# Nine ring slots for the weights in place of eight, three upper parts in place of four, and a split that runs two quarters ahead in two parts

### What is the reference?

```python
proj = rmsnorm(x) @ w_in            # 2048 x about 19,500: q, k, v, gates of two branches
o_a, s_a = chunked_gated_linear_attention(q_a, k_a, v_a, log_g, s_gla)
o_b, s_b = chunked_gated_linear_attention(q_b, k_b, i_b, log_f, s_hg)
merged = sigmoid(m_a) * (o_a @ w_branch_a) + sigmoid(m_b) * (o_b @ w_branch_b)
x = x + merged @ w_out
hid = square(relu(rmsnorm(x) @ w_up))      # 2048 x 8192
x = x + hid @ w_down                       # 8192 x 2048
```

### Which lines change?

The ring has nine slots and the upper parts have three buffers. The split of a quarter is emitted two turns ahead, so that the one of quarter 3 is no longer done ahead of the loop. Each split is two instructions of 1024 columns on either engine, and VectorE starts on the first half once ScalarE has written it. TensorE still waits for the whole quarter. The last three quarters, which are split in four parts, and the one that is fetched early keep their form.

```diff
-RAW_N, PART_N, ACC_N = 8, 4, 3
-
-AHEAD = 3
+RAW_N, PART_N, ACC_N = 9, 3, 3
+
+AHEAD = 2
...
                     for m, cols in enumerate(PIECES):
                         ins = act.activation(w_hi[:, i % PART_N, cols], early[m], ACT.Copy)
-                    ins.then_inc(hi_made, 1)
+                    ins.then_inc(hi_made, 2)
                     return
                 raw_there(act, i)
-                act.activation(w_hi[:, i % PART_N, :], raw_of(i), ACT.Copy).then_inc(hi_made, 1)
+                for cols in FIRST_PIECES:
+                    act.activation(w_hi[:, i % PART_N, cols], raw_of(i)[:, cols], ACT.Copy).then_inc(hi_made, 1)
...
             evac(0, 0, 0)
-            split(3)
...
-                dve.wait_ge(hi_made, i + 1 - FIRST)
                 if i == EARLY:
+                    dve.wait_ge(hi_made, 2 * (i - FIRST) + 2)
...
-                dve.tensor_tensor(lo_of(i), raw_of(i), w_hi[:, i % PART_N, :].bitcast(F32),
-                                  ALU.subtract).then_inc(lo_made, 1)
+                for m, cols in enumerate(FIRST_PIECES):
+                    dve.wait_ge(hi_made, 2 * (i - FIRST) + m + 1)
+                    ins = dve.tensor_tensor(lo_of(i)[:, cols], raw_of(i)[:, cols],
+                                            w_hi[:, i % PART_N, cols].bitcast(F32), ALU.subtract)
+                ins.then_inc(lo_made, 1)
...
             x_fold(3)
-            split(3)
```

### What does the profiler show before the change?

How to read it: one execution, slowest core, us unless ns; L and a number is a source line. 1 busy time by engine, 2 the same in 40 slices (tenths; PEclk the granted TensorE clock), 3 DMA queues, 4 the chain that set the end, 5 groups by cost and what they waited for, 6 DMA issues and landing times.

```text
span 1157.1 us, 15776 instructions; the slowest of 8 cores (1151.7 to 1157.1 us)
## 1 busy us (share of the span) xinstructions
PE 1027.2 (89%) x6306; PEld 795.2 (69%) x6306; DVE 900.3 (78%) x921; ACT 762.9 (66%) x732; POOL 120.2 (10%) x154
## 2 busy tenths in 40 slices
PE   9999999999999999999999989778776777686775
PEld 8888978888888888988898856455444444354453
DVE  5779567766789699689689799787777778777776
ACT  6697576657665676666566677676666676666664
POOL 1004111200031031211211100000000000000000
PEclk9999999999999999999999999999999999988988
DMA  9999798988899799799799899999999999999994
GB/s 277 317 310 295 220 278 282 293 260 270 281 290 337 245 318 327 251 286 309 251 285 303 260 329 337 335 338 344 332 344 343 331 342 344 334 319 341 332 340 144
DMA packets 52313, 349.26 MB, mean 302 GB/s; under 512 B 6146, under 2 KB 6547, under 8 KB 12048
## 3 DMA queue, kind: packets, MB, share of 16 engines
q1 hardware_dynamic: 49248, 338.24, 89.7%
q0 software_dynamic: 2992, 10.01, 2.6%
HBM read 341.61 MB, written 6.62 MB: 301 GB/s over the span
## 4 chain that ended last, share of the span: by engine, by line
PE 48%; DMA 26%; DVE 13%; ACT 6%; issue 4%; POOL 2%; SPq 1%; DVEq 0%; ACTq 0%
DMA raw<-weights 26%; PE acc L762 9%; PE acc L763 8%; DVE w_lo L1243 8%; PE acc L739 7%; PE acc L740 7%; PE acc L741 7%; ACT w_hi L983 5%; PE outs L714 3%; PE scored L714 3%; PE sums L714 2%; POOL tots L645 1%; POOL k L636 1%; DVE hid_t L1352 0%; PE folded L774 0%
## 5 line engine op out<-in xcount | busy, mean ns | idle before, releaser
L1243 DVE TENSOR_TENSOR w_lo<-raw,w_hi 128x2048 fp32r<-128x2048 f32 x314 | 721.8, 2307 | 200.3 <-ACT w_hi L983 197.8
L983 ACT ACTIVATE w_hi<-raw 128x2048 fp32r<-128x2048 f32 x314 | 597.2, 1910 | 145.0 <-DMA raw<-weights 111.8
L739 PE MATMUL acc<-a_parts,w_hi 128*128 128x264 f32 x880 | 254.7, 289 | 3.1 <-DVE w_lo L1243 3.0
L740 PE MATMUL acc<-a_parts,w_hi 128*128 128x264 f32 x880 | 249.5, 284 | 0.0
L741 PE MATMUL acc<-a_parts,w_lo 128*128 128x264 f32 x880 | 249.2, 283 | 0.0
L762 PE MATMUL acc<-w_hi,own_h 128*80 128x512 f32 x416 | 170.2, 409 | 9.6 <-DVE w_lo L1243 6.4
L762 PE MATMUL acc<-w_hi,own_a 128*80 128x512 f32 x320 | 131.0, 410 | 52.7 <-DVE w_lo L1243 49.6
L739 PEld LDWEIGHTS acc<-a_parts,w_hi 128*128 128x128 f32 x880 | 165.8, 188 | 8.0 <-DVE w_lo L1243 6.1
L740 PEld LDWEIGHTS acc<-a_parts,w_hi 128*128 128x128 f32 x880 | 165.9, 189 | 1.6 <-issue 1.0
L741 PEld LDWEIGHTS acc<-a_parts,w_lo 128*128 128x128 f32 x880 | 165.1, 188 | 0.0
L763 PE MATMUL acc<-w_lo,own_h 128*80 128x512 f32 x416 | 164.1, 395 | 0.0
(11 more groups left out here) (233 smaller groups left out, 1002.6 us busy)
## 6 DMA issues: line engine op xcount, KB each, us to landing
raw<-weights SPq DMA_DIRECT2D x314, 1024.0 KB, 11.4
raw<-weights SPq DMA_DIRECT2D x12, 256.0 KB, 14.6
work<-x_t SPq DMA_DIRECT2D x4, 528.0 KB, 9.1
raw<-weights SPq DMA_DIRECT2D x4, 512.0 KB, 12.7
st<-state_gla POOLq DMA_DIRECT2D x4, 512.0 KB, 9.0
gla_prompt<-ps POOLq DMA_DIRECT2D x8, 256.0 KB, 5.5
gla_sample<-st POOLq DMA_DIRECT2D x4, 512.0 KB, 9.1
st<-state_hgrn POOLq DMA_DIRECT2D x4, 256.0 KB, 7.7
```

Source lines behind the costliest of these rows:

```text
L739: pe.matmul(sums, hi[:, cols], a_hi[:, kt, :], start=kt == 0, stop=False)
L740: pe.matmul(sums, hi[:, cols], a_lo[:, kt, :], start=False, stop=False)
L983: act.activation(w_hi[:, i % PART_N, :], raw_of(i), ACT.Copy).then_inc(hi_made, 1)
L1243: dve.tensor_tensor(lo_of(i), raw_of(i), w_hi[:, i % PART_N, :].bitcast(F32), ALU.subtract).then_inc(lo_made, 1)
```

### How fast was the old version?

| what | before |
|---|---|
| time, median of 3 runs | 1157.46 us (1155.81 to 1238.29) |
| profiled execution, time | 1158.88 us |
| profiled execution, span of the slowest core | 1157.1 us |
| TensorE matmul busy | 1027.2 us (89%) |
| VectorE busy | 900.3 us (78%) |
| ScalarE busy | 762.9 us (66%) |
| VectorE splits of 2048 columns | 314, 721.8 us |
| ScalarE splits of 2048 columns | 314, 597.2 us |
| DMA, mean over the span | 302 GB/s |

### What happened to the run time?

The edit cost 1.5% of the run time.

The kernel became slower: 1175.37 us as the median, against 1157.67 us for the kernel before on the same chip. The ratio is 1.0153, with a 95% interval of 1.0139 to 1.0167, or 17.7 us. In some executions the cores of one die or of both ran disturbed at a lower granted clock; the ratios leave these out, and for two kernels further down (lead of two with four upper parts) the times of the two other executions are told in place of a median. The profiled execution took 1172.6 us; the span of its slowest core is 1170.8 us, 13.7 us more than the 1157.1 us of before. So the two traces lie 4 us closer together than the two medians.

The account below looks back on a forecast made before the run. The prediction took TensorE as the limit up to about 690 us, then the stream of weights. Waits growing some 6 us less 3 us for the ninth slot gave +3 us: 1160 us, range 1148 to 1178 us.

Parts of the forecast that it names:

- the ninth slot: At the switch to the second part: one more quarter fetched, 1.05 MB at 339 GB/s, wins about 3.1 us.
- the sign: Whole kernel: slightly slower, +6 - 3 = +3 us; chance 0.11 for slower by over 2%, 0.85 for within 2%.
- the waits behind small stages: Up to about 690 us: with two quarters ready, not three, TensorE's 7.4 us of waits grow by some 6 us.
- What bounds each part: TensorE is the limit up to about 690 us, busy 198.39 of 200 us; then the weight stream at 339 GB/s.
- Longer work: First part, some 170 quarters: splits in two parts take about 28 us more of VectorE and 34 us of ScalarE.
- handing a quarter over sooner: Wins at most the 7.4 us of TensorE's split waits in the first part; does not speed the stream in the second.

### Why the direction was right and the size too small

The forecast was 1160 us, some 3 us slower; the kernel became 17.7 us slower. The main cause is the shorter lead, splits two quarters ahead in place of three: alone, with whole splits, it took the kernel to 1221.4 us, 64.5 us more. Cutting the splits in two gave back 43.5 us of that (1177.8 us with eight slots), and the ninth slot another 2.5 us (1175.4 us).

The forecast had the sign right by the waits behind small stages, which did grow. That the time still fell inside its range of 1148 to 1178 us is in part luck: behind the last token quarter the short lead costs another 27 us with whole splits, and halves save 30 us there. Neither was in its sum, and the two nearly cancel.

**What bounds each part.** The prediction had TensorE as the limit up to about 690 us and the stream of weights behind it. That holds for the kernel before. It was also taken to hold for the changed one, and there the second part is different: between 740 and 1000 us ScalarE never waits for a DMA any more, and waits for TensorE and VectorE instead. Its waits there (total, times, longest), first the longest of the kernel before, then those of the profile after (w_hi is the split, z reads out a finished sum of TensorE, a_parts is a small stage):

```profile
ACT w_hi L983 <- DMA raw<-weights: 68.1, 64, 2.0
```

```profile
ACT z L1038 <- PE acc L763: 36.6, 14, 2.7
ACT z L1038 <- PE folded L714: 14.6, 6, 4.1
ACT a_parts L1069 <- DVEq L1449: 13.5, 13, 1.1
```

and, in the profile after, from 1020 to 1160 us:

```profile
ACT w_hi L984 <- DMA raw<-weights: 37.3, 31, 2.1
```

TensorE enters the second part about 28 us late (its last product of the second branch's projection starts at 731.2 us against 703.4) and finds quarters that have long landed. With halves the engines hand one on every 3.10 us in the up projection (198.2 us for 64), against 3.17 us before, when the stream set the pace. So TensorE works off the landed quarters until the stream is the limit again, and the lag shrinks to 14 us at the end. That is about how far the stream itself is behind there: a quarter that landed at 832.5 us before lands at 846.9 us, and the last whole quarter at 1150.4 us against 1135.5.

**Longer work.** The prediction set 28 us more of VectorE and 34 us more of ScalarE against the change in the first part, from the durations of halves and wholes. The halves keep the two engines busy for 23 and 25 us more over the whole kernel, and for 12.5 and 13.9 us more from 30 to 700 us when they are the only change, under half of that, since the records of halves that follow each other overlap. Alone, with the old lead, they took the kernel to 1154.8 us, 0.14% less than before. That work goes into time in which both engines had been waiting; it is no term of the sum.

**The waits behind small stages.** The mechanism was right: with two split quarters ready in place of three, TensorE waits for splits that stand behind bursts of small stages. This is the term that was mis-sized: the waits from 30 to 700 us were to grow by some 6 us from 7.4 us, a figure that no row had given, and they grew by 16.4 us, to 23.8 us. Three of 2.9 us stand behind the chain that takes the root of a norm; the chain runs from 417.55 to 424.7 us and the split behind it to 427.0 us, while TensorE's ready quarters last to 424.2 us. When only those splits were emitted ahead of the chains, in a kernel with a lead of two, halves, eight slots and four upper parts, the three waits went away and it took 1168.5 us in place of 1175.6 us by the means. So the chains are shown to be a cause, for 7.1 us; the shorter waits that are left were not tried one by one. Some gaps also cost TensorE its clock: after the one at 424.2 us it ran for 3.4 us at 0.50, the lower level. The last token quarter ends 20.6 us later: from 30 us on TensorE is idle for 14.7 us more (19.8 us against 5.1) and busy for 5.9 us more, of which two such stretches make 3.4 us. The second branch's projection right behind adds 7.2 us, with waits for splits of 9.8 us against 4.0.

**What the halves bring.** The prediction allowed handing a quarter over sooner to win at most 7.4 us in the first part and nothing in the second. With the old lead that is so: halves alone won some 2 us. With the short lead this step fails by the most: whole splits hold the stream down to 305 GB/s between 850 and 1000 us, at 3.45 us a quarter in the up projection, and halves bring it to 340 GB/s and 3.10 us. The two edits of the change depend on each other and can't be priced one by one on the kernel before.

**The ninth slot.** The prediction gave it one quarter, 3.1 us. Put back to eight slots, the change took 1177.8 us, 2.5 us more by the medians and 3.9 us by the ratios. That step held, and the traces show the gain late: 1.1 us at the end of the up projection and 4.4 us at the end of the down projection, where the stream is the limit.

**Buffer or order.** Not asked in the prediction: with four upper parts and whole splits, still two ahead, the kernel took 1212.4 and 1214.9 us. So the missing buffer is some 7 us of the 64.5, and the place of the split in the engines' programs is the rest. With halves, eight slots and four upper parts the place alone makes some 21 us: 1154.8 us with splits three ahead, 1176.0 and 1175.2 us with two. The splits of ScalarE and VectorE were moved together each time, so their shares are not told apart.

### What carries over to other kernels?

The lead of a producer in an in-order program has to cover the longest chain of other work that can stand in front of it, not the mean: compare the time from the chain's start to the handover with the time for which the consumer's ready pieces last. An engine with idle time can take more work for nothing and still not take a shorter lead, as VectorE here, which is busy for 78% of the span. When one edit lengthens a loop and another shortens its steps, price them together, and ask of each part of the kernel whether its limit is still the same afterwards.

### What was not expected of the hardware?

A gap of 2.9 us on TensorE, which had run at full clock, was followed by 3.4 us at a granted clock of 0.50, beginning 0.9 us after it had gone back to work; one of the three such gaps was followed by none. With whole splits and the short lead the mean granted clock from 850 to 1000 us was 0.92, against 1.00 in the kernel before and in the change, though TensorE's busy time in that window (105.81 us) is only 2% under that of before (108.04 us). Its longest wait there was 3.0 us, against 1.5 us before, and it got through 432 matmuls, against 464.
